# Second expert table: one 1024-column add over two PSUM banks for each token tile, with the gathered rows placed before it

### What is the reference?

```python
def _peer(h, wq, keys1, keys2, u_tab, v_tab):
    ...
        vals, ci = lax.top_k(cand, PEER_TOPK)
        e = jnp.take_along_axis(i1, ci // PEER_TOPK, axis=-1) * N_KEYS + jnp.take_along_axis(i2, ci % PEER_TOPK, axis=-1)
        g = jax.nn.softmax(vals, axis=-1).astype(xb.dtype)
        a = jax.nn.gelu(jnp.einsum('nd,nhkd->nhk', xb, u_tab[e]))
        return jnp.einsum('nhk,nhkd->nd', g * a, v_tab[e])
...
        xs = xs + g2s * _peer(h, peer_wq[l], peer_keys1[l], peer_keys2[l], peer_u[l], peer_v[l])

    y_prompt = _rmsnorm(xp, norm_final)
    y_sample = _rmsnorm(xs, norm_final)
```

### Which lines change?

The four one-bank PSUM tiles become two tiles of two banks. A token tile's 24 matmuls (both halves) fill one tile, PE signals once for the 24, and one DVE instruction of 1024 columns adds them, so a group has four adds in place of eight. The `total` matmul of the next group follows token tile 1 (r == 1 of four) where it followed half tile 2 (r == 2 of eight). In DVE's order a gathered row precedes add 0, another stands before add 1, the others before add 3.

```diff
--- before.py
+++ after.py
@@ -2120,12 +2120,12 @@
             g2row = sb(c, "g2row", [P, 2, D])
             diag = lin.raw_all[:, VG * NLAT:].rearrange("p (k n) -> p k n", k=2 * KC)
             st = sb(c, "st", [P, 5, NT])
-            YB = 4
-            ps_y = [pb(c, f"y_ps{b}", [P, 512]) for b in range(YB)]
+            YB = 2
+            ps_y = [pb(c, f"y_ps{b}", [P, 2, 512]) for b in range(YB)]
             ps_g = pb(c, "ps_g", [P, 2, 512])
             second.total_ps = pb(c, "ps_tot", [P, 2, 2])
             npass = VGROUPS // 2
-            R = 2 * (NLAT // P)
+            R = NLAT // P
             upto = [0] + [-(-PICKS * (g + 1) // (VGROUPS - 1)) for g in range(VGROUPS - 1)]
             block = c.enter_context(nc.Block())
 
@@ -2201,11 +2201,11 @@
                     q = R * gp + r
                     dve.wait_ge(s(f"vp_y_inv{gp}"), i + 1)
                     dve.wait_ge(s(f"y_mm{gp}"), R * i + r + 1)
-                    sums = acc[:, 1 + r // 2, (r % 2) * 512:(r % 2) * 512 + 512]
+                    sums, out = acc[:, 1 + r, :], ps_y[q % YB][:, :, :].rearrange("p h n -> p (h n)")
                     if i == gp == 0:
-                        ins = V.tensor_scalar(sums, ps_y[q % YB][:, :], second.yinv[:, gp:gp + 1], None, ALU.mult)
+                        ins = V.tensor_scalar(sums, out, second.yinv[:, gp:gp + 1], None, ALU.mult)
                     else:
-                        ins = V.scalar_tensor_tensor(out=sums, in0=ps_y[q % YB][:, :], scalar=second.yinv[:, gp:gp + 1], in1=sums,
+                        ins = V.scalar_tensor_tensor(out=sums, in0=out, scalar=second.yinv[:, gp:gp + 1], in1=sums,
                                                      op0=ALU.mult, op1=ALU.add)
                     ins.then_inc(s(f"y_add{q % YB}"), 1)
 
@@ -2228,28 +2228,23 @@
                     rows = rows_of(2 * i + gp)
                     for c_ in range(VG):
                         second.multiply(dve, j, ngp, c_)
+                    add_row(next(rows))
                     add_up(i, gp, 0)
-                    add_up(i, gp, 1)
-                    add_row(next(rows))
                     second.scales(dve, j, ngp)
-                    add_up(i, gp, 2)
                     second.split_v(dve, j, ngp, 0)
                     second.split_v(dve, j, ngp, 1)
-                    add_up(i, gp, 3)
+                    add_row(next(rows))
+                    add_up(i, gp, 1)
                     second.split_v(dve, j, ngp, 2)
                     second.split_v(dve, j, ngp, 3)
-                    add_up(i, gp, 4)
                     second.split_a(dve, j, ngp, 0)
                     second.split_a(dve, j, ngp, 1)
-                    add_up(i, gp, 5)
+                    add_up(i, gp, 2)
                     second.split_a(dve, j, ngp, 2)
                     second.split_a(dve, j, ngp, 3)
-                    add_row(next(rows))
-                    add_up(i, gp, 6)
-                    add_row(next(rows))
-                    add_up(i, gp, 7)
                     for k in rows:
                         add_row(k)
+                    add_up(i, gp, 3)
 
                 def first_group():
 
@@ -2259,12 +2254,11 @@
                     for c_ in range(VG):
                         second.split_v(dve, 0, 1, c_)
                     add_up(0, 0, 0)
-                    add_up(0, 0, 1)
                     for c_ in range(VG):
                         second.split_a(dve, 0, 1, c_)
-                    for r in range(2, R):
+                    for r in range(1, R):
                         add_up(0, 0, r)
-                        for k in rows if r == R - 1 else (next(rows),) if r % 2 else ():
+                        for k in rows if r == R - 1 else (next(rows),):
                             add_row(k)
 
                 def residual(k):
@@ -2274,8 +2268,8 @@
                         dve.wait_ge(s("g2"), 4)
                         dve.wait_ge(s("ld7"), 16 * (NT + 1))
                     else:
-                        for r in (2 * k - 2, 2 * k - 1):
-                            dve.wait_ge(s(f"y_add{(R + r) % YB}"), (2 * R // YB) * (npass - 1) + (R + r) // YB + 1)
+                        r = k - 1
+                        dve.wait_ge(s(f"y_add{(R + r) % YB}"), (2 * R // YB) * (npass - 1) + (R + r) // YB + 1)
                     link(V.tensor_tensor(acc[:, k, :], acc[:, k, :], g2row[:, min(k, 1), :], ALU.mult))
                     V.tensor_tensor(x2[k][:, :], x2[k][:, :], acc[:, k, :], ALU.add).then_inc(s("resid"), 1)
 
@@ -2301,8 +2295,7 @@
                         mixed(i, 1, i + 1, 0)
                 residual(0)
                 for k in range(1, NT):
-                    add_up(npass - 1, 1, 2 * k - 2)
-                    add_up(npass - 1, 1, 2 * k - 1)
+                    add_up(npass - 1, 1, k - 1)
                     residual(k)
                     variance(k - 1)
                     if k > 1:
@@ -2319,17 +2312,18 @@
                     v_hi, v_lo, a_hi, a_lo = (t_[gp] for t_ in (second.v_hi, second.v_lo, second.a_hi, second.a_lo))
                     for r in range(R):
                         q = R * gp + r
-                        ts = slice((r // 2) * P, (r // 2) * P + P)
-                        ds_ = slice((r % 2) * 512, (r % 2) * 512 + 512)
-                        out = ps_y[q % YB][:, :]
+                        ts = slice(r * P, r * P + P)
                         pe.wait_ge(s(f"y_add{q % YB}"), (2 * R // YB) * i + q // YB)
-                        for c_ in range(VG):
-                            hi, lo = a_hi[:, c_, ts], a_lo[:, c_, ts]
-                            nc.tensor.matmul(out, hi, v_hi[:, c_, ds_], start=(c_ == 0), stop=False)
-                            nc.tensor.matmul(out, hi, v_lo[:, c_, ds_], start=False, stop=False)
-                            last = nc.tensor.matmul(out, lo, v_hi[:, c_, ds_], start=False, stop=(c_ == VG - 1))
+                        for half in (0, 1):
+                            ds_ = slice(half * 512, half * 512 + 512)
+                            out = ps_y[q % YB][:, half, :]
+                            for c_ in range(VG):
+                                hi, lo = a_hi[:, c_, ts], a_lo[:, c_, ts]
+                                nc.tensor.matmul(out, hi, v_hi[:, c_, ds_], start=(c_ == 0), stop=False)
+                                nc.tensor.matmul(out, hi, v_lo[:, c_, ds_], start=False, stop=False)
+                                last = nc.tensor.matmul(out, lo, v_hi[:, c_, ds_], start=False, stop=(c_ == VG - 1))
                         last.then_inc(s(f"y_mm{gp}"), 1)
-                        if r == 2 and ngp is not None:
+                        if r == 1 and ngp is not None:
                             second.total(pe, j, ngp)
 
                 def modulation(g):
```

### What did one profiled run look like?

One profiled execution on the slowest core, in us unless ns is written; L12 is line 12 of the kernel. 1 busy time (PEld: TensorE's weight loads), 2 busy tenths in 40 slices (PEclk: granted clock), 3 DMA queues, 4 the chain that ended last, 5 costly groups with the idle time before them and its releaser, 6 DMA issues. The chain is left out here.

```text
span 2529.7 us, 34466 instructions
## 1 busy us (share of the span) xinstructions
PE 2281.5 (90%) x12048; PEld 1256.9 (50%) x12048; DVE 1857.5 (73%) x4157; ACT 1201.4 (47%) x1694; POOL 379.0 (15%) x267
## 2 busy tenths in 40 slices
PE   6799997984998989889888998999699999999997
PEld 3576664441665754435545454554244444444443
DVE  2555316454655357889989899886489999999999
ACT  1433433234444234555545554555555555555553
POOL 0000000000000000222212122334022222222220
PEclk9899997996998989999999998999899999999999
DMA  9422220001522154665666656789687777788871
GB/s 392 185 69 62 106 94 13 1 0 59 208 76 90 53 193 145 225 217 178 254 221 238 245 199 240 263 323 350 244 333 299 292 297 296 292 297 299 307 299 67
DMA packets 154470, 507.03 MB, mean 200 GB/s; under 512 B 13376, under 2 KB 46944, under 8 KB 145376
## 3 DMA queue, kind: packets, MB, share of 16 engines
q1 hardware_dynamic: 94576, 296.12, 32.6%
q0 software_dynamic: 36864, 134.23, 14.4%
q10 hardware_dynamic: 22896, 75.07, 7.5%
HBM read 421.93 MB, written 83.44 MB: 200 GB/s over the span
## 5 line engine op out<-in xcount | busy, mean ns | idle before, releaser
L1733 POOL DMA_INDIRECT row<-u_rows_dram,picked x128 | 193.5, 1512 | 1477.2 <-DVE picked L1982 917.6
L231 PE MATMUL u_ps<-h_hi,lin_hi 128*128 128x512 f16 x1024 | 398.8, 389 | 7.6 <-PEq L64 7.6
L210 ACT ACTIVATE lin_hi<-lin_raw,lin_wsc 128x1024 f16<-128x1024 f32 x196 | 224.5, 1146 | 381.2 <-DVE lin_wsc L123 291.3
L231 PE MATMUL u_ps<-h_lo,lin_hi 128*128 128x512 f16 x1024 | 397.8, 388 | 0.0
L231 PE MATMUL u_ps<-h_hi,lin_lo 128*128 128x512 f16 x1024 | 396.9, 388 | 0.0
L216 DVE SCALAR_TENSOR_TENSOR lin_lo<-lin_raw,lin_wsc,lin_hi 128x1024 f16<-128x1024 f32 x196 | 251.3, 1283 | 176.7 <-ACT lin_hi L210 176.3
L1670 POOL DMA_INDIRECT row<-v_dram,picked x128 | 178.2, 1392 | 530.4 <-DVE acc L2216 450.0
L175 ACT ACTIVATE lin_junk<-lin_raw 128x1024 bf16<-128x1024 f32 x196 | 204.5, 1043 | 102.9 <-DMA lin_raw<-w_all_dram 102.5
L2330 PE MATMUL y_ps<-region 128*128 128x512 f16 x512 | 194.8, 380 | 0.0
L2329 PE MATMUL y_ps<-region 128*128 128x512 f16 x512 | 194.7, 380 | 0.0
L2328 PE MATMUL y_ps<-region 128*128 128x512 f16 x512 | 194.6, 380 | 0.0
(11 more groups left out here) (375 smaller groups left out, 4116.1 us busy)
## 6 DMA issues: line engine op xcount, KB each, us to landing
lin_raw<-w_all_dram SPq DMA_DIRECT2D x196, 512.0 KB
act_scratch<-activated ACTq DMA_DIRECT2D x128, 256.0 KB
wgt_scratch<-region ACTq DMA_DIRECT2D x8, 4096.0 KB, 16.3
region<-v_dram SPq DMA_DIRECT2D x16, 2048.0 KB
oh_buf<-v_dram SPq DMA_DIRECT2D x16, 2048.0 KB
proj<-w_mod_dram SPq DMA_DIRECT2D x16, 1536.0 KB, 12.0
region<-wgt_scratch SPq DMA_DIRECT2D x16, 1024.0 KB, 9.9
region<-act_scratch SPq DMA_DIRECT2D x16, 1024.0 KB
```

The source lines that it names most:

```text
L210: nc.scalar.activation(self.hi[b][:], self.raw[b][:], ACT.Copy, scale=self.wsc[:, b:b + 1]).then_inc(self.sem("head", b), 1)
L231: last = nc.tensor.matmul(self.ps[b % 2][:, half, 0:ts.stop - ts.start], w_[:, kc, :], x_[:, kc, ts], start=(j == 0 and kc == 0), stop=(j ...
L1733: nc.gpsimd.indirect_dma_start(out=row[j % NG][:], out_offset=None, in_=a["u_rows"], in_offset=bass.IndirectOffsetOnAxis(ap=rows0[:, j:j + ...
```

### What were the times without the change?

| | |
|---|---|
| median of three runs | 2526.81 us (2526.75 to 2528.89) |
| profiled execution | 2531.47 us, span 2529.7 us |
| mean granted clock of PE | 0.951 |
| busy in the span | PE 90%, DVE 73%, ACT 47%, POOL 15% |
| products of the second table on PE | from 1827.0 us to 2515 us of the span |
| 2150 to 2250 us of the span | PE 97.25, DVE 96.04, ACT 53.61 us busy of 100, granted clock 1.00 |

### What did the forecast say?

The prediction took the path from the later total to the last split, before which PE can't start the next group, as the bound: 30 x 2.7 = 81 us more, forecast 2608 us, between 2590 and 2624 us.

### Faster or slower?

Change in run time: +3.0%.

The changed kernel takes 2602.2 us (median of four runs, 2599.2 to 2604.8) and the kernel before 2526.8 us on the same chip: ratio 1.0297, 95% interval 1.0278 to 1.0316, or 75 us more. The profiled executions differ by 68.3 us (spans 2529.7 and 2598.0 us).

A forecast was written before the change was run, and what follows sets the result against it.

The forecast's parts named there:

- The delayed total and the longer stretch: Next group's preparation: total at 10.5 us, not 7.9, stretch 1.6 us longer, last split at 23.8, period 21.2 to about 23.9.
- PE's wait for the two-bank tile: Before token tile 3, which add 1 frees late: PE waits about 1.5 us, hidden in the longer group.
- Thirty groups at 2.7 us each: Second table: thirty groups of this kind each lengthen by 2.7 us, 81 us; the last group adds under 1 us.
- The saving on the adds: DVE's wider adds: a pair saves 0.2 us, a group 0.9 us of DVE, less where the starts overlap.
- the prediction's own case against itself: Unseen slack lets splits end in time: 0.4 us a group, 12 us gained, 2515 us; faster by over 0.2%: chance 0.04.

### Why was the prediction right, and where its sizes were off?

**The main cause.** The kernel became slower, 2602.2 us in place of 2526.8, because the last part of the preparation of the next group starts later and takes longer. That part begins when DVE reads a total of squares, which PE makes by a small matmul. With two-bank tiles this matmul stands after 48 matmuls of the running group instead of 36, so it comes 10.4 us after the group's start and not 7.9. From DVE's reading of it the last split, after which alone PE may start the next group, took 11.3 us before and takes 13.0 us now, as a gathered row and two adds of 1024 columns stand in this stretch where three adds of 512 columns stood. A plain group, one with four gathered rows, lasts 23.83 us and not 21.20. With the total put back behind 36 matmuls, and nothing else, the changed kernel took 2543.4 us: this one place is 59 of the 75 us. The same move alone in the kernel before cost 30 us (2558.2 against 2528.3), about 3 of them from a lower granted clock after two of PE's pauses, so the other half of the 59 exists only together with the longer stretch.

**The delayed total and the longer stretch: right.** The prediction put the total at 10.5 us, the last split at 23.8 and the next group at 23.9 us. In the trace they are at 10.4, 23.7 and 23.9 us. The row in the stretch was tested alone: moved behind the last split it took exactly its 1.2 us from each plain group (2571.9 us in all).

**PE's wait for the two-bank tile is hidden: right.** The prediction expected a wait of about 1.5 us before a group's last token tile, whose PSUM tile add 1 frees, and took it for harmless. It is 1.67 us, and it would be easy to blame the two large tiles. With add 1 placed ahead of the gathered row beside it, that wait fell to 0.48 us, the wait for the splits grew from 1.06 to 2.26 us, and the time stayed at 2602.2 us.

**Thirty groups at 2.7 us each: too much.** That product made 81 us; the measured difference was 75, and 68 in the profiled pair. Between the totals of the first and the last of these thirty groups there are 29 intervals, which grew by 69.4 us, 2.39 each. Plain groups did grow by 2.6 us. But three intervals with a fifth gathered row lasted 23.4, 23.4 and 22.5 us before, and after they last 23.8 as all others: the new idle time of DVE, 2.15 or 2.31 us before an ordinary total, swallows the fifth row. The trace of before showed these groups as well, and the prediction did not look for them.

**The saving on the adds: smaller than 0.9 us, and without a free place.** The prediction priced the wide add at a row's 1276 ns, which is what it measured. From durations it took 0.9 us a group, less where starts overlap, and left this out of its sum. Starts tell what an engine gives back: two 512-column adds take 1.32 us from start to start, one of 1024 columns 1.19, so it is 0.5 us a group, and 0.2 of that go to two rows that now follow each other. Nor could it be seen: while the period hung on the total, DVE only idled more. With the total back, DVE's list set the period, and in it the wait for ACT's first head had grown from about 0.45 to 1.26 us, because the add that stood in it (the third 512-column add) was gone. Minus 0.3 and plus 0.8 us is 0.5 us, nearly the 0.6 between 21.20 and 21.79 us, and it is why 15 us stayed. With the total back and a row in that wait the group lasted 20.86 us and the kernel took 2516.6 us, 12 us less than before the change. That is near the 2515 us of the prediction's own case against itself, in which the splits end in time and DVE's saving fills PE's short waits; but it takes two further edits to get there.

**Fewer and larger instructions.** In the traces 512 more columns cost 531 ns (745 to 1276), so some 214 ns of a 512-column add don't depend on the columns. The Trainium skill (VectorE: DVE Perf Modes, section "The TRN2 errata — SBUF-src ops pay a fixed extra latency per instruction") says that instructions that read SBUF expose a fixed latency between them, which a single large tile pays once and many small tiles pay each time. The adds read `acc` from SBUF, and the traces agree that a part is paid by the instruction; they don't show what it consists of. What the saving is worth was decided elsewhere: the changed kernel has 128 fewer adds (128 in place of 256) and is 75 us slower.

**What stays open.** With the total back and the row behind the splits the kernel took 2555.0 us, 12 us more than with the total back alone. Chained rows explain 0.18 us a group and late gathers about 7 us over three intervals; this was read from the trace and not tried by a run of its own. Nor was a run made that fills the wait for ACT's first head and leaves the place of the total as changed.

### What carries over to other kernels?

In a software pipeline over engines look for the instruction with which the next step's preparation begins, and measure its distance from the step's start: coarser tiles move it in units of a tile, and here 12 matmuls of delay cost up to 59 us where the fewer instructions could give 15 at the best (0.5 us in each of 30 groups). When an instruction is merged or moved, ask what idle time it had been filling. And of two waits on the same engine, the shorter or later one may be the only one that counts: move one and see whether the other grows by as much.

### What did the runs show of the hardware?

A row add that waits for the one just before it on the same engine starts 1.39 us after it, while a row add followed by independent work lets that start 1.19 us after it, though each lasts 1.28 us. DVE reads two adjacent PSUM banks in one instruction at 1276 ns for 1024 columns, no slower than from SBUF (1278 ns).

In the changed kernel PE's pauses of up to 1.68 us in every group left its granted clock at 1.00, the 2.4 GHz level, through the whole stretch from 1900 to 2440 us. In other runs the clock did fall for a few us, to starts 0.43 us apart, the 1.2 GHz level. With add 1 ahead of the row, PE paused 2.12 to 2.29 us before each group, and the clock fell after 2 of these 29 pauses. With the total moved in the kernel before, it fell after pauses of 2.28 and 2.83 us and not after one of 2.38 us, and with the total back and the row behind the splits once, after one of 1.72 us. So a pause of about 2 us can cost more than itself, but its length alone did not decide it.
